# Gated recurrence: where the next head's first weight slab is split

## The diff under test

The split of head h + 2's first slab moves, on ScalarE and VectorE, from the event of tile 16 to that of tile 26, which follows the transposed keys and precedes the states. Nothing else moves. The step that only projects head 0 keeps its two splits (`n == 16`).

```diff
+LATE = 26
 def hgrn_step(events, q, h):                                  # ScalarE
                 for kind, j, n in events:
                     if kind in ("tiles", "fresh"):
-                        if j % 16 == 0:
+                        if j in (0, LATE) or n == 16:
                             split_hi()
 def hgrn_step(events, q, h, hnext, ada_col=None):             # VectorE
                 for kind, j, n in events:
                     if kind in ("tiles", "fresh"):
-                        if j == 16 or kind == "fresh":
+                        if j == LATE or n == 16:
                             split_lo()
                         elif j in (6, 9):
                             split_lo(j // 9)
```

## The computation

```python
def hgrn_layer(h, mix, a, lb, w_in, g_out, w_out):
    q, f, i, g = jnp.split(h @ w_in, 4, axis=-1)
    log_forget = jnp.logaddexp(jnp.log(lb), jnp.log1p(-lb) + jax.nn.log_sigmoid(ff))
    k = (1.0 - lb) * jax.nn.sigmoid(-ff)
    o, S = mix(a, heads(jax.nn.silu(q)), heads(k), heads(i), heads(log_forget))
    o = rmsnorm(o, ...)
    return (o * jax.nn.silu(g)) @ w_out, S
# mix, for each chunk:  o = o_inter + attn @ v;  S = exp(b_last) * S + (k * exp(b_last - b))^T @ v
```

## The kernel as it stood

| | |
|---|---|
| median of three runs (lowest to highest) | 2679.28 us (2669.55 to 2681.07) |
| profiled execution: time, span | 2676.03 us, 2674.5 us |
| TensorE busy | 2403.6 us (90%) |
| VectorE busy | 1103.3 us (41%) |
| ScalarE busy | 674.0 us (25%) |
| TensorE in the chain that ended last | 85% |

### Profiler output for the unedited kernel

The page is one execution under the profiler, slowest core; times in us unless marked ns, Lnnn a source line. Parts: engine busy times, 40 slices in busy tenths (PEclk is TensorE's granted clock), DMA queues, the critical chain, the costliest instruction groups (busy, mean ns, idle before and its releaser), DMA issues.

```text
span 2674.5 us, 45289 instructions
## 1 busy us (share of the span) xinstructions
PE 2403.6 (90%) x19628; PEld 2263.1 (85%) x19628; DVE 1103.3 (41%) x1821; ACT 674.0 (25%) x854; POOL 58.9 (2%) x88
## 2 busy tenths in 40 slices
PE   3999999798988689999987999998787778999997
PEld 2899999788987589999987999998666458999996
DVE  2433233454546753333345333335554325333333
ACT  1312122322223131211234221214333213211212
POOL 2000000000000000000000000000000100000000
PEclk7999999899999699999998999999998979999998
DMA  7443452433434034434432543321112412323321
GB/s 250 127 157 126 126 170 92 131 114 97 130 101 143 18 94 158 155 112 149 128 95 84 173 147 110 93 69 56 66 37 87 179 72 66 95 78 95 95 75 52
DMA packets 316746, 294.44 MB, mean 110 GB/s; under 512 B 15558, under 2 KB 290077, under 8 KB 315585
## 3 DMA queue, kind: packets, MB, share of 16 engines
q1 hardware_dynamic: 309152, 256.15, 30.7%
q0 software_dynamic: 7456, 36.28, 3.6%
HBM read 284.88 MB, written 7.51 MB: 109 GB/s over the span
## 4 chain that ended last, share of the span: by engine, by line
PE 85%; DVE 7%; DMA 2%; ACT 2%; issue 1%; POOL 1%; SPq 0%; DVEq 0%; ACTq 0%; POOLq 0%
PE ps L646 24%; PE ps L647 23%; PE ps L648 23%; PE ps L674 2%; PE ps L888 2%; PE ps L1158 1%; DMA raw<-in_hg_w_in 1%; PE ps L1179 1%; PE ps L1200 1%; DVE rstd L1719 1%; DVE rstd L1913 1%; PE ps L1128 1%; ACT w_hi L1284 1%; PE ps L1109 1%; PE ps L924 1%
## 5 line engine op out<-in xcount | busy, mean ns | idle before, releaser
L646 PE MATMUL ps<-hn_hi,w_hi 128*128 128x260 f32 x3680 | 1067.4, 290 | 53.8 <-DVE hn_lo L1735 47.1
L648 PE MATMUL ps<-hn_hi,w_lo 128*128 128x260 f32 x3680 | 1050.3, 285 | 0.0
L647 PE MATMUL ps<-hn_lo,w_hi 128*128 128x260 f32 x3680 | 1049.9, 285 | 0.0
L646 PEld LDWEIGHTS ps<-hn_hi,w_hi 128*128 128x128 f32 x3680 | 705.5, 192 | 80.0 <-issue 72.2
L647 PEld LDWEIGHTS ps<-hn_lo,w_hi 128*128 128x128 f32 x3680 | 705.1, 192 | 0.0
L648 PEld LDWEIGHTS ps<-hn_hi,w_lo 128*128 128x128 f32 x3680 | 705.0, 192 | 0.0
L1663 DVE TENSOR_TENSOR w_lo<-raw,w_hi 128x2048 fp32r<-128x2048 f32 (+5 forms) x200 | 381.4, 1908 | 427.4 <-ACT w_hi L1284 427.1
L1284 ACT ACTIVATE w_hi<-raw 128x2048 fp32r<-128x2048 f32 (+4 forms) x193 | 319.9, 1657 | 764.4 <-DMA raw<-in_w_ffn_gu 509.5
L647 PE MATMUL ps<-hid_lo,w_hi 128*128 128x260 f32 x1408 | 398.7, 283 | 0.0
L646 PE MATMUL ps<-hid_hi,w_hi 128*128 128x260 f32 x1408 | 398.2, 283 | 0.0
L648 PE MATMUL ps<-hid_hi,w_lo 128*128 128x260 f32 x1408 | 397.8, 283 | 0.0
(11 more groups left out here) (316 smaller groups left out, 1856.4 us busy)
## 6 DMA issues: line engine op xcount, KB each, us to landing
raw<-in_w_ffn_gu SPq DMA_DIRECT2D x176, 512.0 KB
raw<-in_w_ada SPq DMA_DIRECT2D x144, 512.0 KB
raw<-in_w_ffn_down SPq DMA_DIRECT2D x96, 384.0 KB
raw<-in_hg_w_in SPq DMA_DIRECT2D x32, 512.0 KB
raw<-in_w_ffn_down SPq DMA_DIRECT2D x32, 256.0 KB
raw<-in_kv_w_ada SPq DMA_DIRECT2D x16, 512.0 KB
ss<-in_state_hgrn POOLq DMA_DIRECT2D x8, 512.0 KB, 7.3
out<-ss POOLq DMA_DIRECT2D x8, 512.0 KB, 3.6
```

What stands on the lines that cost most here:

```text
L646: pe.matmul(out[:, t, :], wh, xh[:, c], start=start, stop=False)
L647: pe.matmul(out[:, t, :], wh, xl[:, c], start=False, stop=False)
L648: mm = pe.matmul(out[:, t, :], wl, xh[:, c], start=False, stop=stop)
```

## Expected

TensorE sets the pace in layer 0's recurrence. Removing 5.3 us a head less a new 2.7 us stop gives 15.6 us in six, or 6 us with lowered clock; 12 us was taken: 2667 us, range 2658 to 2676.

## Measured

The kernel now needs 0.59% less time.

The changed kernel takes 2664.09 us (median of 11 runs, 2655.32 to 2665.37) against 2679.28 us (11 runs, 2669.55 to 2681.77). The ratio is 0.9941, interval 0.9928 to 0.9954: 15 us less. The profiled execution took 2655.32 us, its span is 2653.7 us; it is the shortest of the 11, so what is counted in its trace holds for that one execution.

The account below looks back on a forecast made before the run.

Parts of the forecast that it names:

- VectorE's place in its list of work: Layer 0 recurrence: VectorE waits 4.78 us for ScalarE's copy, subtracts 2.29 us, then does its level work; TensorE waits 4.22 us.
- The new stop: At the states: VectorE done about 616.8 us, states end 618.2, TensorE wants them about 615.5; about 2.7 us a head.
- The clock: Behind each old stop, 3.2 us at granted clock 0.50 cost about 1.6 us; whether the shorter stop lowers it stayed open.
- the choice of 12 us: Total gain taken between 15.6 us (new stops don't lower the clock) and 6 us (they lower it as the longer ones do).
- The way to a slower time: More waits follow the state chain, each new stop is 6 us and lowers the clock: about 2693 us; chance of slower 0.03.

## Afterwards

### Why the prediction was right

**Main cause.** The change gains because the split no longer stands where its weights have not landed. Before, VectorE waited 4.78 us in the middle of a head for ScalarE's copy of a weight slab, which could start only when the DMA landed, 6.62 us after its order; behind it TensorE stopped for about 3.7 us in each of six heads, 22.2 us in all. Loading an eighth of those weights, with the split left at its old place and its work unchanged, took the time from 2675.73 to 2645.18 us and the stop from 4.22 to 0.16 us in one head; that shows the landing as the cause. All six stops are gone in the changed kernel.

**The order it acts through.** The prediction read the stop as VectorE's place in its list of work: the next level's work stands behind the subtraction. With VectorE's subtraction alone moved to tile 26, ScalarE still waiting 4.98 us for the landing, the time fell from 2675.73 to 2647.87 us. So that holds. The Trainium skill, page "PSUM — Partial Sum Buffer", section "Engine vs sequencer instructions", says that the queues of ScalarE and VectorE are strictly first in, first out. This case's traces agree: before, VectorE did none of its level work in the 4.78 us, though that level's products (from 595.94 us, 1.09 us long) had ended at 597.03 us, 4.13 us ahead of the subtraction at 601.16.

**The new stop.** Forecast from the rows of before: the split behind the transposed keys would delay the states and stop TensorE for about 2.7 us a head. Measured: 2.17 to 2.18 us in each of six, 13.0 us in all. The difference is mostly in where TensorE stood. The forecast took it to want the states where its products for the outputs begin, 4.3 us behind the start of the transposition (615.5 less 611.20 us in the trace of before). But TensorE does two of those products without the states (from 603.84 us, 0.38 us long) and came to its wait at 604.21 us (606.38 - 2.17), 4.69 us behind the start of the transposition at 599.52; the states ended 0.2 us sooner than forecast. That this stop kept the rest of the gain is shown by two runs, with the kernel before at 2675.73 us beside them. With VectorE's half of the split behind the states the kernel took 2641.31 us, and with both halves just ahead of the transposition 2639.70 us; in either the recurrence, from the first head's first level to the first sum of squares behind it, took 279.20 us at a granted clock of 1.00, against 299.27 us with the change and 313.27 us before.

**The clock.** Before, TensorE ran at half of its full clock (1.2 instead of 2.4 GHz) for a while behind all six stops. The prediction charged 1.6 us a head for it and left open whether the shorter stop would cost the same; measured, the old stops cost 1.9 us a head, 11.2 us in all. Behind the new ones the clock fell at four of the six, at 1.7 us each, 6.8 us in all. That count is of one execution.

**The sum.** Forecast: a gain of 12 us, between 6 us (clock lowered behind every new stop) and 15.6 us (behind none); the 12 was a choice between the two. Measured: 14.0 us in the two traces (9.2 us of waiting, 4.4 us of clock, 0.4 us not assigned) and 15.2 us in the medians. The likeliest time was 2667, measured 2664.09, inside the range of 2658 to 2676. That they come so close is in part luck, as three terms were off and two of them cancel. The new stops were 3.2 us shorter in all than forecast (13.0 against 16.2 us), and the clock behind them cost 3.2 us more than the choice of 12 us left for it (6.8 against 3.6 us). What is left of the difference is the clock behind the old stops, 1.6 us more than charged (11.2 against 9.6 us). Nor was the outcome the one held likeliest: a gain of over 0.5% had been given a chance of 0.42, one within 0.5% a chance of 0.55; measured was 0.59%, interval 0.46 to 0.72%. The way to a slower time, in which more waits follow the states and each new stop grows to 6 us, did not come true: the longest was 2.2 us.

The change thus gains less than half of what lay there: the stop and its clock were worth 34 us of the recurrence (313.27 - 279.20), and 20 us of it came back as a stop, with its clock, at the new place.

### What to carry to other kernels

An operation whose input lands late holds back everything behind it on its engine, so it goes where its input has landed; but it also goes where its engine isn't about to be waited for. Ask this of each of its halves apart: at the new place ScalarE's copy stands behind its copy of the keys, and VectorE waited 2.69 us for it just ahead of the states. Once the copy was there, the 2.29 us of subtraction cost nothing: with both halves just ahead of the transposition, or with VectorE's half behind the states, TensorE did not stop for it. And a stop in a busy TensorE is to be priced with the slow clock behind it, which here was half as much again (11.2 us on 22.2 us).

### What the runs showed of the hardware

Stops of equal length do not cost the same clock. In the changed kernel, six stops of 2.17 to 2.18 us were followed by a granted clock of 0.66 over 5 us four times and of 1.00 twice; the six stops of 3.54 to 4.22 us of before were all followed by the lower clock, and six stops of up to 0.7 us (the kernel before with VectorE's subtraction alone moved to tile 26) were followed by no lower clock, the whole recurrence having 1.00. What sets the four apart from the two, no run here shows. The Trainium skill, page "TensorE: Matmul & The Clock Gate", Part 1, says that the clock is throttled by default, that activity releases it, and that the number of slow products differs between runs of one kernel. The traces here agree with the second in that a busy TensorE got its full clock back (1.00 ahead of each of the six new stops, 0.66 over the 5 us behind four of them); the default no run here shows, and the last they show only within one execution, where of six stops of one length four were followed by the slow clock.

The spread of one kernel's times goes with that clock: of the 11 executions of the changed kernel, the three from 2655.32 to 2656.42 us had a mean granted clock of 0.953 or 0.954, the eight from 2662.05 to 2665.37 us one of 0.946 to 0.949.
